# Differential attention in an encoder layer: output evicted in two halves, norms' logarithm and exponential in separate steps

## The edit

The copy of banks 4 and 5 becomes two copies of one bank each, and the next group's products wait for their own bank's copy. The attention-value products raise their semaphore themselves, ahead of the ones products of steps 13 to 15, which raise one of their own (s_dzo) that frees the exponential's tile. The logarithm of the sums stays in step 2 and its exponential moves to step 3; the logarithm of the squares stays in step 12, writes to SBUF instead of bank 7, and its exponential moves to step 13, so that bank 7 is free after the logarithm. VectorE's last multiplication moves from step 13 to step 14.

```diff
@@ -443,7 +443,8 @@
         s_rsw, RSW0 = (s_dvw, s_rotw), (16, 32)
         s_qkw = [sem("qk_w_loaded%d" % i) for i in range(2)]
         s_rpj, s_rope = sem("rot_projected"), sem("rope_vector")
-        s_vpj, s_vsa, s_vsv = sem("v_projected"), sem("v_stored_scalar"), sem("v_stored_vector")
+        s_vpj, s_vsa, s_vsv = sem("v_projected"), sem("v_stored_scalar_or_da_ones_products"), sem("v_stored_vector")
+        s_dzo, DZO0 = s_vsa, 8
         s_pj, s_pjs, s_rot = sem("qk_projected"), sem("qk_stored"), sem("rot_moved")
         s_ds, s_de, s_dav, s_dz = sem("da_scores"), sem("da_exp"), sem("da_av"), sem("da_z_added")
         s_zp, s_dev, s_drb = sem("da_z_summed"), sem("da_out_stored"), sem("da_zinv_spread")
@@ -536,16 +537,17 @@
             hh = g // 4
             e = E3[n % 4]
             pe.wait_ge(s_de, n + 1)
-            if kc == 0 and g:
-                pe.wait_ge(s_dev, g)
+            for c in range(2):
+                if kc == 0 and g:
+                    pe.wait_ge(s_dev, 2 * g - 1 + c)
+                ins = pe.matmul(ps[4 + c], VTM[:, kc, hh * 128:(hh + 1) * 128], e[:, c * 512:(c + 1) * 512], start=kc == 0, stop=kc == 15)
+            ins.then_inc(s_dav, 1)
             if kc == DZ and g:
-                pe.wait_ge(s_dna, 4 * g)
-            for c in range(2):
-                ins = pe.matmul(ps[4 + c], VTM[:, kc, hh * 128:(hh + 1) * 128], e[:, c * 512:(c + 1) * 512], start=kc == 0, stop=kc == 15)
+                pe.wait_ge(s_dna, 4 * g - 1)
             if kc >= DZ:
                 for c in range(2):
                     ins = pe.matmul(ps[7], (ones_lo, ones_hi)[c], e[:, c * 512:(c + 1) * 512], start=kc == DZ and c == 0, stop=False)
-            ins.then_inc(s_dav, 1)
+                ins.then_inc(s_dzo, 1)
             if kc == 15:
                 pe.wait_ge(s_dz, (DZ - 1) * (g + 1))
                 for c in range(2):
@@ -597,9 +599,11 @@
             act.wait_ge(s_pj, 8 * hh + b + 1)
             act.copy(qkT[hh % 2][b // 4][:, (b % 4) * 512:(b % 4 + 1) * 512], ps[6]).then_inc(s_pjs, 1)
 
-        def zinv_act(act, g):
+        def zlog_act(act, g):
             act.wait_ge(s_zp, g + 1)
             act.activation(ps[7], ps[7], AF.Ln).then_inc(s_dna, 1)
+
+        def zinv_act(act, g):
             act.wait_ge(s_dna, 4 * g + 1)
             act.activation(zinv, ps[7], AF.Exp, scale=-1.0).then_inc(s_dna, 1)
 
@@ -607,11 +611,13 @@
             act.wait_ge(s_dnv, 4 * g + 3)
             act.activation(osq, oa, AF.Square).then_inc(s_dsq, 1)
 
+        def rootlog_act(act, g):
+            act.wait_ge(s_dss, g + 1)
+            act.activation(ob, ps[7], AF.Ln, bias=epsc).then_inc(s_dna, 1)
+
         def root_act(act, g):
-            act.wait_ge(s_dss, g + 1)
-            act.activation(ps[7], ps[7], AF.Ln, bias=epsc).then_inc(s_dna, 1)
             act.wait_ge(s_dna, 4 * g + 3)
-            act.activation(ob, ps[7], AF.Exp, scale=-0.5).then_inc(s_dna, 1)
+            act.activation(ob, ob, AF.Exp, scale=-0.5).then_inc(s_dna, 1)
 
         def da_act(act):
             for n in range(256):
@@ -621,21 +627,30 @@
                 if n >= 4:
                     g4, k4 = divmod(n - 4, 16)
                     act.wait_ge(s_dav, n - 3)
-                    act.wait_ge(s_dz, (DZ - 1) * g4 + min(max(k4, 1), DZ - 1))
+                    if k4 < DZ:
+                        act.wait_ge(s_dz, (DZ - 1) * g4 + max(k4, 1))
+                    else:
+                        act.wait_ge(s_dzo, DZO0 + (16 - DZ) * g4 + k4 - DZ + 1)
                 act.activation(E3[n % 4], psum[:, 1024 * (n % 2):1024 * (n % 2) + 1024], AF.Exp, scale=0.125).then_inc(s_de, 1)
                 b, p = divmod(l, NP)
                 if hh < 3 and 0 < b <= 8 and p == 0:
                     proj_act(act, hh + 1, b - 1)
                 if g and kc == 2:
+                    zlog_act(act, g - 1)
+                if g and kc == 3:
                     zinv_act(act, g - 1)
                 if g and kc == 9:
                     square_act(act, g - 1)
                 if g and kc == 12:
+                    rootlog_act(act, g - 1)
+                if g and kc == 13:
                     root_act(act, g - 1)
+            zlog_act(act, 15)
             zinv_act(act, 15)
             v_act(act, 0)
             square_act(act, 15)
             v_act(act, 2)
+            rootlog_act(act, 15)
             root_act(act, 15)
             v_act(act, 4)
             v_act(act, 6)
@@ -675,15 +690,17 @@
             dve.wait_ge(s_dav, 16 * (g + 1))
             if g:
                 dve.wait_ge(s_dnv, 4 * g)
-            dve.tensor_copy(oab, psum[:, 2048:3072]).then_inc(s_dev, 1)
+            dve.tensor_copy(oa, ps[4]).then_inc(s_dev, 1)
+            dve.tensor_copy(ob, ps[5]).then_inc(s_dev, 1)
 
         def first_dve(dve, g):
             dve.wait_ge(s_drb, 2 * g + 1)
-            dve.wait_ge(s_dev, g + 1)
+            dve.wait_ge(s_dev, 2 * g + 1)
             dve.tensor_tensor(oa, oa, ps[7], ALU.mult).then_inc(s_dnv, 1)
 
         def second_dve(dve, g):
             dve.wait_ge(s_drb, 2 * g + 2)
+            dve.wait_ge(s_dev, 2 * g + 2)
             dve.scalar_tensor_tensor(ob, ob, cols[:, 21:22], ps[7], ALU.mult, ALU.mult).then_inc(s_dnv, 1)
             dve.wait_ge(s_dnv, 4 * g + 2)
             dve.tensor_tensor(oa, oa, ob, ALU.add).then_inc(s_dnv, 1)
@@ -699,7 +716,7 @@
                     first_dve(dve, g - 1)
                 if g and kc == 6:
                     second_dve(dve, g - 1)
-                if g and kc == 13:
+                if g and kc == 14:
                     out_dve(dve, g - 1)
             evict_dve(dve, 15)
             first_dve(dve, 15)
@@ -816,6 +833,7 @@
         def hg_sp(sp):
             sp.wait_ge(s_dav, 256)
             sp.wait_ge(s_dz, 16 * (DZ - 1))
+            sp.wait_ge(s_zp, 16)
             sp.dma_start(out=tri2[0], in_=c_triu).then_inc(s_prm, 16)
             sp.dma_start(out=tri2[1], in_=c_tril).then_inc(s_prm, 16)
             sp.wait_ge(s_dss, 16)
@@ -870,7 +888,7 @@
                 if tc == 0:
                     pe.wait_ge(s_hgv, 16)
                 if tc == 2:
-                    pe.wait_ge(s_dev, 16)
+                    pe.wait_ge(s_dev, 32)
                 if tc >= 4:
                     pe.wait_ge((s_va, s_vv)[tc % 2], (tc - 4) // 2 + 1)
                 for j in range(8):
```

## The computation

```python
s = jnp.einsum('bgqd,bgkd->bgqk', q_blk, k)
p = jax.nn.softmax(s, axis=-1).reshape(B, DA_HEADS, 2, Q_BLOCK, L)
a = p[:, :, 0] - lam * p[:, :, 1]
o = jnp.einsum('bhqk,bhkv->bhqv', a, v)
...
o = rms_norm(o, subln_g) * (1.0 - lambda_init)
```

## Baseline

| what | value |
|---|---|
| time, median of 3 runs | 2486.01 us (2480.57 to 2486.51) |
| the profiled execution's own time | 2486.35 us |
| its span, slowest core | 2484.8 us |
| spans of the 8 cores | 2467.8 to 2484.8 us |
| granted clock of the cores | 0.949 to 0.961 |
| TensorE busy over the span | 2202.8 us (89%) |
| stage, 115 to 500 us: TensorE busy | 367.13 of 385.00 us, granted clock 0.98 |
| stage, 115 to 500 us: ScalarE, VectorE busy | 301.23 us, 286.03 us |

### Its profile

One profiled execution on the slowest core, in us unless ns is written; L12 is line 12 of the kernel. 1 busy time (PEld: TensorE's weight loads), 2 busy tenths in 40 slices (PEclk: granted clock), 3 DMA queues, 4 the chain that ended last, 5 costly groups with the idle time before them and its releaser, 6 DMA issues.

```text
span 2484.8 us, 40026 instructions; the slowest of 8 cores (2467.8 to 2484.8 us)
## 1 busy us (share of the span) xinstructions
PE 2202.8 (89%) x12283; PEld 1782.9 (72%) x12283; DVE 1337.4 (54%) x2521; ACT 925.1 (37%) x1611; POOL 486.7 (20%) x794
## 2 busy tenths in 40 slices
PE   6999999898888999998988889888988888988893
PEld 5655554477777888788877778777777777777772
DVE  6667777838885443466324344443444444444465
ACT  6577778847765445322011111111111101111155
POOL 1100000004541010001122222222222222222245
PEclk9899999999988999998899999999999999999997
DMA  8200001011103241118799999999999999999997
GB/s 246 60 14 13 26 5 39 1 41 36 34 27 109 70 125 52 55 77 266 236 336 339 335 340 335 336 338 336 338 337 335 337 338 337 333 337 337 337 330 272
DMA packets 106325, 509.15 MB, mean 205 GB/s; under 512 B 15797, under 2 KB 16842, under 8 KB 71754
## 3 DMA queue, kind: packets, MB, share of 16 engines
q0 software_dynamic: 90912, 462.83, 58.6%
q1 hardware_dynamic: 15210, 43.76, 5.3%
HBM read 483.46 MB, written 26.21 MB: 205 GB/s over the span
## 4 chain that ended last, share of the span: by engine, by line
PE 61%; DMA 16%; DVE 11%; issue 7%; ACT 4%; DVEq 1%; POOL 1%; ACTq 0%; SPq 0%; POOLq 0%
PE psum L1832 14%; DMA SR<-w_gate_up 12%; PE psum L1859 7%; PE psum L544 6%; PE psum L416 6%; PE psum L1231 5%; PE psum L531 4%; PE psum L1845 4%; DVE acc L1984 4%; PE psum L1801 2%; PE psum L513 2%; DMA RB<-w_gate_up 2%; PE psum L247 1%; PE psum L1817 1%; PE psum L877 1%
## 5 line engine op out<-in xcount | busy, mean ns | idle before, releaser
L1832 PE MATMUL psum<-RB,SR 128*128 128x256 f32 x3264 | 447.7, 292 | 57.2 <-DMA SR<-w_gate_up 56.6
L1832 PEld LDWEIGHTS psum<-RB,SR 128*128 128x128 f32 x3264 | 422.9, 197 | 89.3 <-issue 82.9
L1967 DVE TENSOR_TENSOR RB<-sgt,psum 128x256 fp32r<-128x256 f32 x256 | 107.7, 421 | 636.7 <-ACT sgt L1907 624.9
L1907 ACT ACTIVATE sgt<-psum 128x256 f32<-128x256 f32 x256 | 98.0, 383 | 854.2 <-PE psum L1832 851.8
L1984 DVE TENSOR_TENSOR acc<-acc,psum 128x512 f32<-128x512 f32 x448 | 286.3, 680 | 0.7 <-PE psum L1859 0.5
L625 ACT ACTIVATE SR<-psum 128x1024 fp32r<-128x1024 f32 x256 | 257.1, 1027 | 74.3 <-PE psum L531 65.3
L1859 PE MATMUL psum<-RB 128*128 128x512 f32 x960 | 270.5, 403 | 13.4 <-DVE RB L1974 10.9
L1768 POOL DMA_DIRECT2D SR<-w_down x204 | 108.8, 533 | 711.2 <-PE psum L1845 679.4
L1845 PE MATMUL psum<-SR,RB 128*128 128x512 f32 x816 | 221.0, 393 | 1.2 <-DVE RB L1967 1.2
L416 PE MATMUL psum<-RA,SR 128*128 128x512 f32 x832 | 212.7, 404 | 3.5 <-DVEq L150 1.8
L667 DVE TENSOR_TENSOR zacc<-zacc,SR 128x1024 f32<-128x1024 f32 x160 | 195.9, 1224 | 36.8 <-ACT SR L625 26.8
(11 more groups left out here) (323 smaller groups left out, 3357.6 us busy)
## 6 DMA issues: line engine op xcount, KB each, us to landing
SR<-w_gate_up POOLq DMA_DIRECT2D x204, 1024.0 KB
SR<-w_down POOLq DMA_DIRECT2D x204, 512.0 KB
RB<-w_gate_up POOLq DMA_DIRECT2D x52, 1024.0 KB, 14.8
RB<-w_down POOLq DMA_DIRECT2D x52, 512.0 KB, 17.3
x<-x SPq DMA_DIRECT2D x16, 512.0 KB, 7.9
SR<-w_hg POOLq DMA_DIRECT2D x16, 512.0 KB, 4.0
kvw<-w_kv POOLq DMA_DIRECT2D x16, 512.0 KB, 4.2
h<-wos SPq DMA_DIRECT2D x16, 512.0 KB, 2.7
```

The lines of the kernel that those rows point to most:

```text
L1832: ins = pe.matmul(ps[4 + f % 2][:, h * 256:(h + 1) * 256], wgu_b[i][:, h, j, :], xs3[ex % 2][:, j, :], start=j == 0, stop=j == 7)
```

## A guess before measuring

TensorE was taken to bound the differential-attention stage; 6.9 us of eviction waits plus 2.5 to 4 us from the norms made 9.4 to 10.9, less about 1 given back, leaving 9 us: 2477 us, range 2470 to 2484.

## Timing with the edit

Run time stayed within half a per cent, down by 0.43%.

The change makes the kernel faster: 2473.49 us, median of 4 runs (2469.24 to 2477.49), beside 2486.26 us (2480.57 to 2488.61) before. The ratio is 0.9957, 95% interval 0.9942 to 0.9971, so 7 to 14 us. The forecast was 2477 us, between 2470 and 2484. The times and ratios here leave out executions in which the cores of one die ran at a lower granted clock and took longer.

The account below looks back on a forecast made before the run.

Parts of the forecast that it names:

- TensorE bounds the stage, only its idle time can be won: Differential-attention stage: TensorE is the limit, 367 of 385 us busy at nearly full clock, leaving only its idle time to win.
- The eviction wait of 6.9 us: TensorE's 14 waits for VectorE's copy, at most one per query group: releasing it about 0.47 us earlier removes all 6.9 us.
- The halves: Copy of banks 4 and 5: first half takes near 0.69 us, freeing bank 4 near 433.8 and bank 5 near 434.5.
- The norms, 2.5 to 4 us: TensorE's 10.5 us in 17 waits for ScalarE's exponential: logarithm and exponential one step apart win 2.5 to 4 us.
- The sum, 9.4 to 10.9 us less 1 us given back in the last groups: Eviction and norms gains together, less about 1 us returning as other waits in the last four groups, leave 9 us.
- The gain reaches the end: Stages behind differential attention start when it ends, so the gain was expected to reach the kernel's end.
- The strongest way to the other side, 2494 us: TensorE meets scalar and vector chains, split copy delays the exponentials' sum; each group loses 0.5 us net; slower given 0.06.

## Afterwards

### Why the prediction was right

**The main cause.** TensorE was the limit of the differential-attention stage and stayed so: its work between the ends of group 0 and group 15 is 342.9 us before and 342.8 after, and its idle time fell from 17.9 to 7.9 us. The whole gain in that stretch, 9.9 us of 360.6, is idle time of TensorE, and the two places that lost it are its wait for VectorE's eviction (6.9 to 0 us) and for ScalarE's exponentials (10.5 to 7.8 us). The experiments say which edits did it: releasing the copy ahead of the ones products, together with taking the norms' logarithm and exponential one step apart. With these two and one undivided copy the stretch took 350.4 us, as little as with the whole change (350.7).

**TensorE bounds the stage, only its idle time can be won: right.** The busy times above are equal.

**The eviction wait of 6.9 us goes: right as to the wait, wrong as to its worth alone.** The early release brought the copy forward by 0.48 us where 0.47 was forecast, the half copies took 0.69 and 0.68 us, and no wait for them is left in the records but 0.07 us on the second half. But with the early release and the halves alone, and the norms as before, the stretch fell by 3.0 us, not 6.9: the waits for ScalarE grew from 10.5 to 14.1 us. TensorE, let through at the group's edge, ran into ScalarE's back-to-back logarithm and exponential two steps later, and waited 0.56 us there, where it had not waited before.

**The halves: mis-judged.** The prediction counted them as what frees bank 4 in time, ahead of TensorE. By its own figures one undivided copy, brought forward by 0.47 us, would have ended at 434.30, and TensorE came at 434.26. With one copy released early TensorE waited 0.2 us at the edge in 6 groups, and the stretch was 0.3 us shorter than with halves; with halves but the late release it took 354.3 us. With the norms changed alone it was 356.2 us; from there the early release takes 5.8 us and the halves take 1.9. The release is what counts. The halves cost a second instruction: VectorE's work in the stretch is 276.7 us with them and 275.7 without.

**The norms, 2.5 to 4 us: right as to the waits, too low as to their worth.** In the whole change the waits for ScalarE fell by 2.7 us, inside the forecast. But alone this part took 4.4 us from the stretch, and on top of the eviction part 6.9 (357.6 to 350.7). The prediction did not count what a back-to-back pair costs ScalarE itself. Three independent exponentials took 2.90 us where one takes 1.03, so they overlap by about 0.1 us, and the exponential that reads the logarithm's result did not: in the kernel before it began 0.09 us after the logarithm's end (448.69 plus 0.66 against 449.44), while with a scores exponential in between each starts 0.11 to 0.13 us before the end of the one ahead. From the logarithm's start to the next exponential's it had been 1.24 us of ScalarE's time for the two (448.69 to 449.93); apart they take up 0.57 and 0.52 us (433.64 to 434.21 and 435.11 to 435.63). The Trainium skill, page "ScalarE: Activation LUTs", section "What ACT_TABLE_LOAD costs", says that activations back to back overlap by about 93 ns; this trace agrees, with (3 x 1.03 - 2.90) / 2 = 0.095 us. I did not test the overlap by itself, so its share of the 6.9 us stays open. What is shown for the pairs' stand is this: with the first pair alone put back to back again, and nothing else changed, the stretch took 352.8 us, 2.1 more. The other 4.8 us go with the second pair, and there the edit also writes the logarithm to SBUF, moves VectorE's last multiplication one step later and lets TensorE into bank 7 after the logarithm. No run separates these from the stand of the pair; the waits of TensorE have no row for bank 7 in any of the kernels.

**The sum, 9.4 to 10.9 us less 1 us given back in the last groups: right, partly by compensation.** As waits the terms came out, 6.9 and 2.7 us gone. As the worth of each part alone they did not: the eviction part gave 3.0 us and the norms 4.4, and the last 2.5 of the 9.9 us exist only with both in place. The 1 us given back was the right size: a late group took 22.50 us before and 21.54 after (402.25 to 423.79), 0.96 less, so 3.8 us for four, against the 4.8 that their waits of 0.66 and 0.54 us made. What came back is a wait of 0.21 us per group behind the first exponential pair.

**The gain reaches the end: right.** The mean span of the eight cores fell by 10.5 us, of which the stretch has 9.9. From the end of group 15 to the end of the span it was 1981.3 us before (2475.3 less 494.0) and 1980.7 after (2464.8 less 484.1): the stages behind ate nothing of it.

**The strongest way to the other side, 2494 us: not taken.** This was that TensorE, its slack gone, runs into the chains of ScalarE and VectorE, that the second copy delays the sum of exponentials, and that each group loses 0.5 us more than it wins. TensorE did run into ScalarE's chain where the norms stood as before, but only for part of what it had won. The second copy cost 0.3 us in the stretch with the new norms and 0.5 with the old, 0.02 to 0.03 us per group.

### What to carry to other kernels

A wait that a profile names is not what its removal gives. The engine goes on to its next appointment, and if another engine is nearly as busy, the wait turns up there under a new name: 6.9 us of named waits gave 3.0 us here. And a wait can be hidden: in the kernel with halves and late release 0.2 us were named for the eviction, and the early release took 3.6 us from it, of which 2.1 us had been waits inside merged busy rows and 0.8 us gaps of about 0.13 us that got no name. So take away the neighbouring holds together, and price them as a set. When a copy is late, look first at what releases it: putting the signal ahead of work that the copy does not depend on was worth 5.8 us with the norms changed, cutting the copy in two 1.9, and nothing once the signal was early. And try independent work between two dependent activations: a logarithm and its exponential took up 1.24 us of ScalarE back to back, and 0.57 and 0.52 us with a scores exponential between them.

### What the runs showed of the hardware that I had not expected

The cores differ by 10 us before the changed stretch begins, and most of that is TensorE's clock. Group 0 ended between 129.2 and 138.8 us in the kernel before and between 130.3 and 139.8 us in the one after. Windows of 4 us, of core 0 before:

```profile
102.00:106.00 4.00, 2.44 (x10) 0.91 (x8) 2.26 (x3) 3.35 (x4) 1.12 (x2) 1.00 0.49 69
106.00:110.00 4.00, 1.99 (x5) 0.94 (x5) 1.47 (x2) 0.00 (x0) 0.00 (x0) 0.73 0.72 258
110.00:114.00 4.00, 4.00 (x9) 2.12 (x9) 1.23 (x1) 2.05 (x2) 0.00 (x0) 0.50 0.09 16
...
122.00:126.00 4.00, 4.00 (x10) 2.00 (x10) 2.28 (x3) 2.05 (x2) 0.00 (x0) 0.50 0.00 0
126.00:130.00 4.00, 4.00 (x13) 2.02 (x11) 1.58 (x2) 1.95 (x2) 0.00 (x0) 0.71 0.00 0
130.00:134.00 4.00, 4.00 (x17) 2.02 (x15) 2.45 (x2) 3.10 (x5) 0.00 (x0) 1.00 0.00 0
```

and of core 2 of the same execution:

```profile
102.00:106.00 4.00, 1.68 (x8) 0.81 (x6) 3.14 (x3) 2.21 (x3) 0.39 (x1) 0.98 0.86 271
106.00:110.00 4.00, 4.00 (x11) 1.93 (x10) 1.23 (x1) 1.07 (x2) 0.00 (x0) 0.60 0.08 16
110.00:114.00 4.00, 4.00 (x16) 2.01 (x15) 2.64 (x3) 3.08 (x4) 0.00 (x0) 1.00 0.04 8
```

The column behind the last busy count is the granted clock. TensorE had been partly idle on both as the stage began, 2.44 and 1.99 us busy of 4 on the one and 1.68 on the other, and the clock fell to 0.50, the level of 1.2 GHz. On core 2 it was back at 1.00 by 110 us; on core 0 it stayed at 0.50 until past 126 us, with TensorE busy all the time, at 10 matmuls in 4 us instead of 16. From 110 to 126 us core 0 started 39 matmuls and core 2 65; at core 2's pace the 26 are 6.4 us of work, an estimate of its share in the 9.6 us between the two ends of group 0. Which cores draw the long spell changes from execution to execution. In the kernel before they were cores 0 and 4 (group 0 ended at 138.8 and 137.5 us), in the one after core 2 (139.8 us), and in each of these two profiled executions they were the cores with the longest spans. The Trainium skill, page "TensorE: Matmul & The Clock Gate", section "Part 1: The HAM clock gate (the "warmup" mystery)", tells of a gate with these two levels, released by activity; the two levels agree with the trace, and the spell of some 16 us at 0.50, with TensorE busy in all of it, is this trace's own.
